# First projection tile behind each feed-forward block: chunk by chunk, on one half of PSUM

### What does this kernel compute?

```python
x = x + 0.5 * swiglu(rms_norm(x, g_ffn1[l]), w_ffn1_up[l], w_ffn1_down[l])
h = rms_norm(x, g_mix[l])
... h @ w_in_a          # layer 0: "ina"
x = x + mix @ w_out[l]
x = x + 0.5 * swiglu(rms_norm(x, g_ffn2[l]), w_ffn2_up[l], w_ffn2_down[l])
k, v = split(rms_norm(x, g_kv) @ w_kv)      # before layer 1: "kv"
... h @ w_in_b          # layer 1, behind its first feed-forward block: "inb"
```

### Which lines change?

The first tile of ina and kv, which went token tile by token tile with all 8 chunks in each, now goes chunk by chunk with all five token tiles in each (`natural_first`); inb's first tile went by chunks already. All three now wait for 15 down tiles instead of 16 before they begin; the 16th is waited for just before the norm's sums, which now stand behind the third chunk from the end, with the norm's spread one chunk later. The weights of that first tile are split one step earlier: on ScalarE before the last tile but one is awaited, on VectorE right behind the update of the last tile but one, ahead of the gained chunks 4 and 5.

```diff
@@ product
-                if norm is not None and k == 3:
+                if norm is not None and k == chunks - 3:
+                    pe.wait_ge(S.down_done, sevens[2].down(16))
                     norm_sums_pe(pe, norm)
-                if norm is not None and k == 5:
+                if norm is not None and k == chunks - 2:
                     norm_spread_pe(pe, norm)
@@ natural_product loses ready= and norm=; new beside it:
+        def natural_first(pe, n, w_hi, w_lo, nth, norm, regions_free):
+
+            pe.wait_ge(S.lo_ready, n + 1)
+            last = None
+            for k in range(KD):
+                pe.wait_ge(S.nl_ready, 8 * nth + k + 1)
+                for t, at, rows in token_tiles():
+                    out = region(0)[0:rows, t // 2, (t % 2) * 256:(t % 2) * 256 + 256]
+                    for step, (w, a) in enumerate(((w_hi, act_hi), (w_hi, act_lo), (w_lo, act_hi))):
+                        last = pe.matmul(out, a[:, k, at:at + rows], w[:, k, :],
+                                         start=(k == 0 and step == 0 and t % 2 == 0), stop=(k == KD - 1 and step == 2),
+                                         skip_group_check=True)
+                if k == KD - 3:
+                    pe.wait_ge(*regions_free)
                     norm_sums_pe(pe, norm)
+                if k == KD - 2:
                     norm_spread_pe(pe, norm)
             last.then_inc(S.tile_done, 1)
@@ seven_act, last part
-                        if i == 3:
+                        if i == 2:
                             act.wait_ge(S.part_done, W.done(W.n - 2))
                             split_hi(act, BASE_FFN[q], 0)
                         act.wait_ge(S.down_done, W.down(tile + 1))
@@ seven_dve, last part
-                    if i == 3 and last_part and g is not None:
-                        split_lo(dve, BASE_FFN[q], 0)
                     dve.wait_ge(S.part_done, W.done(v + 2))
...
                     dve.tensor_tensor(x, x, work[:, 0:2 * TOK], ALU.add).then_inc(S.down_done, 1)
+                    if i == 2 and last_part and g is not None:
+                        split_lo(dve, BASE_FFN[q], 0)
                     if last_part and g is not None:
                         for k in (2 * i, 2 * i + 1):
                             gained_lo(dve, k, gains, nth)
@@ ina_pe (kv_pe and inb_pe alike, with sevens[1] and sevens[2])
-            pe.wait_ge(S.down_done, sevens[0].down(16))
+            pe.wait_ge(S.down_done, sevens[0].down(15))
...
-                    natural_product(pe, n, j, w_hi, w_lo, 256, ready=(S.nl_ready, 8 * nth), norm=norm)
+                    natural_first(pe, n, w_hi, w_lo, nth, norm, (S.down_done, sevens[0].down(16)))
```

More of the change, by code:

```diff
@@ L648, in token_tiles, with natural_product @@
             return [(t, t * P, P if t < 4 else NSA) for t in range(TT)]
-        def natural_product(pe, n, j, w_hi, w_lo, width, ready=None, norm=None):
+        def natural_product(pe, n, j, w_hi, w_lo, width):
             start_tile(pe, n, j)
@@ L656, in natural_product @@
                 for k in range(KD):
-                    if ready is not None and t == 0:
-                        pe.wait_ge(ready[0], ready[1] + k + 1)
                     for step, (w, a) in enumerate(((w_hi, act_hi), (w_hi, act_lo), (w_lo, act_hi))):
@@ L661, in natural_product @@
                                          start=(k == 0 and step == 0), stop=(k == KD - 1 and step == 2))
-                if norm is not None and t == 1:
+            last.then_inc(S.tile_done, 1)
+        def natural_first(pe, n, w_hi, w_lo, nth, norm, regions_free):
[11 more added lines that the diff above has]
+                    pe.wait_ge(*regions_free)
                     norm_sums_pe(pe, norm)
-                if norm is not None and t == 2:
+                if k == KD - 2:
                     norm_spread_pe(pe, norm)
@@ L2441, in kv_pe @@
         def kv_pe(pe, nth, norm):
-            pe.wait_ge(S.down_done, sevens[1].down(16))
+            pe.wait_ge(S.down_done, sevens[1].down(15))
             for t in range(6):
@@ L2446, in kv_pe @@
                     pe.wait_ge(S.rinv_kept, norm + 1)
-                natural_product(pe, BASE_KV + t, t % 2, w_hi, w_lo, 256, ready=(S.nl_ready, 8 * nth) if t == 0 else None,
-                                norm=norm if t == 0 else None)
+                if t == 0:
+                    natural_first(pe, BASE_KV, w_hi, w_lo, nth, norm, (S.down_done, sevens[1].down(16)))
+                else:
+                    natural_product(pe, BASE_KV + t, t % 2, w_hi, w_lo, 256)
             pe.wait_ge(S.k_ready, 3)
@@ L2546, in inb_pe @@
         def inb_pe(pe, nth, norm):
-            pe.wait_ge(S.down_done, sevens[2].down(16))
+            pe.wait_ge(S.down_done, sevens[2].down(15))
             for t in range(4):
```

### Where does the old version spend its time?

One profiled execution on the slowest core, in us unless ns is written; L12 is line 12 of the kernel. 1 busy time (PEld: TensorE's weight loads), 2 busy tenths in 40 slices (PEclk: granted clock), 3 DMA queues, 4 the chain that ended last, 5 costly groups with the idle time before them and its releaser, 6 DMA issues.

```text
span 2633.7 us, 42360 instructions
## 1 busy us (share of the span) xinstructions
PE 2475.6 (94%) x18035; PEld 2335.3 (89%) x18035; DVE 1750.7 (66%) x2239; ACT 1006.0 (38%) x1419; POOL 100.4 (4%) x205
## 2 busy tenths in 40 slices
PE   6999999899989799999998999999898979999998
PEld 6999999899756599999998999999886559999998
DVE  7878778683354338787785487786843735877867
ACT  6424334443122325343343343342424644433422
POOL 1000000000111100000000100000101020000000
PEclk8999999999988789999999899999997989999999
DMA  5233222222212221322222322323322052223232
GB/s 179 73 92 104 73 80 81 64 69 81 66 55 71 68 64 49 113 89 84 86 81 81 118 82 79 98 71 107 120 73 77 1 175 65 89 77 92 71 107 69
DMA packets 292368, 221.99 MB, mean 84 GB/s; under 512 B 14665, under 2 KB 284257, under 8 KB 292180
## 3 DMA queue, kind: packets, MB, share of 16 engines
q1 hardware_dynamic: 283028, 185.84, 23.6%
q0 software_dynamic: 9152, 33.43, 3.9%
HBM read 206.78 MB, written 12.45 MB: 83 GB/s over the span
## 4 chain that ended last, share of the span: by engine, by line
PE 61%; DVE 26%; issue 5%; DMA 4%; ACT 4%; SPq 1%; DVEq 0%; ACTq 0%
PE psum L1306 19%; PE psum L634 10%; PE psum L1242 10%; PE psum L660 7%; DVE wlo L1075 6%; DMA raw<-in_w_ffn_up 4%; PE psum L2653 1%; DVE raw L1094 1%; DVE raw L1092 1%; DVE mixed L1411 1%; DVE raw L1089 1%; PE psum L1926 1%; DVE hs_lo L1415 1%; PE psum L1228 1%; DVE work L1544 1%
## 5 line engine op out<-in xcount | busy, mean ns | idle before, releaser
L1070 ACT ACTIVATE whi<-raw 128x1024 fp32r<-128x1024 f32 (+2 forms) x424 | 409.0, 974 | 721.7 <-PE psum L1306 336.1
L1075 DVE TENSOR_TENSOR wlo<-raw,whi 128x1024 fp32r<-128x1024 f32 (+2 forms) x424 | 474.0, 1119 | 159.6 <-ACT whi L1070 159.3
L1242 PE MATMUL psum<-act_hi,whi 128*128 128x288 f32 x1040 | 307.4, 296 | 6.1 <-DVE wlo L1075 6.1
L1242 PE MATMUL psum<-act_lo,whi 128*128 128x288 f32 x1040 | 306.0, 294 | 0.0
L1242 PE MATMUL psum<-act_hi,wlo 128*128 128x288 f32 x1040 | 305.9, 294 | 0.0
L1306 PE MATMUL psum<-hs_hi,whi 128*128 128x288 f32 x1408 | 302.6, 296 | 2.3 <-DVE hs_lo L1415 2.3
L1306 PE MATMUL psum<-hs_hi,wlo 128*128 128x288 f32 x1408 | 302.0, 295 | 0.0
L1306 PE MATMUL psum<-hs_lo,whi 128*128 128x288 f32 x1408 | 302.0, 295 | 0.0
L1242 PE MATMUL psum<-bx_hi,whi 128*128 128x288 f32 x960 | 287.0, 299 | 6.5 <-DVE wlo L1075 3.2
L1242 PE MATMUL psum<-bx_hi,wlo 128*128 128x288 f32 x960 | 284.9, 297 | 0.0
L1242 PE MATMUL psum<-bx_lo,whi 128*128 128x288 f32 x960 | 281.2, 293 | 0.0
(11 more groups left out here) (463 smaller groups left out, 4796.2 us busy)
## 6 DMA issues: line engine op xcount, KB each, us to landing
raw<-in_w_ffn_up SPq DMA_DIRECT2D x352, 256.0 KB, 3.7
raw<-in_w_ffn_down SPq DMA_DIRECT2D x96, 384.0 KB, 3.1
raw<-in_w_ffn_down SPq DMA_DIRECT2D x32, 256.0 KB, 2.7
raw<-in_w_out SPq DMA_DIRECT2D x16, 512.0 KB, 4.4
raw<-in_w_in_a SPq DMA_DIRECT2D x14, 512.0 KB, 4.7
raw<-in_w_in_a SPq DMA_DIRECT2D x16, 384.0 KB, 3.9
raw<-in_w_kv SPq DMA_DIRECT2D x12, 512.0 KB, 4.2
vpg<-in_cache_v POOLq DMA_DIRECT2D x16, 384.0 KB, 4.1
```

The source lines that it names most:

```text
L1070: act.activation(hi_slots[W.slot[v]][:, 0:n], raw_q[quarter][:, 0:n], ACT.Copy).then_inc(S.part_hi, 1)
L1075: dve.tensor_tensor(lo_slots[W.slot[v]][:, 0:n], raw_q[quarter][:, 0:n], hi_slots[W.slot[v]][:, 0:n].bitcast(F32), ALU.subtract).then_inc( ...
L1242: last = pe.matmul(psum[:, bank + s, 0:HALF], w[:, k, s, :], a[name][:, k, :], start=(k == 0 and step == 0), stop=(k == QD - 1 and step == 2))
```

### What were the times without the change?

| | |
|---|---|
| median of 3 runs | 2640.55 us (2631.76 to 2641.08) |
| span of the profiled execution | 2633.7 us |
| TensorE busy | 2475.6 us, 94% of the span |
| VectorE busy | 1750.7 us, 66% |
| ScalarE busy | 1006.0 us, 38% |
| mean granted TensorE clock | 0.955 of full speed |
| projection tiles behind ina and kv blocks, L660 | 1440 matmuls from 467.4 us on |

### What happened to the run time?

New time over old: 0.9886, so faster.

| | before | with the change |
|---|---|---|
| median, runs | 2636.16 us, 4 (2629.95 to 2641.08) | 2601.54 us, 4 (2597.24 to 2613.78) |
| span of the profiled execution | 2633.7 us | 2595.6 us |
| TensorE busy | 2475.6 us, 94% | 2460.7 us, 95% |

The ratio is 0.9886, with a 95% interval of 0.9864 to 0.9907: 2636.16 us less 30.1 us (24.5 to 35.9). The two medians differ by 34.6 us, which lies inside that interval. The two spans differ by more, 38.1 us, as the profiled execution with the change was the fastest of its four.

What follows compares the result with a forecast made beforehand. TensorE's path, bound by its matmuls, was to shorten by 7.3 us of wait and about 2 us of clock, about 9 us a block, 27 us for three: 2640.55 less 27, 2613.5 us, range 2603 to 2624.

Steps and rivals of the forecast that it cites:

- 7.3 us of wait and about 2 us of clock in each block: First projection tile behind each feed-forward block: TensorE's 8.0 us wait shrinks to about 0.7, and the clock stays up.
- TensorE's clock falls in the pause and costs a second time: First tile after the pause starts at half clock; a pause of 0.7 us should leave it up, about 2 us more.
- the other side: Early split on VectorE stops TensorE in mid-tile and keeps its clock low: 2.3 us lost in each block, about 2647 us.
- the norm's spread, now one chunk behind its sums, may wait 0.5 us in the third block: Third feed-forward block, first tile behind it: the spread, moved closer to its sums, may wait some 0.5 us.

### Why was the prediction right, and where it was not?

**The main cause, shown.** The first projection tile behind each of three feed-forward blocks used to wait 8.03 us for VectorE's last update of x_t and now waits 0.67 us for the split of its weights, and runs at full clock from its start. From the end of the last down product to the end of that tile, the time falls from 26.7 to 17.4 us (ina), from 26.3 to 17.4 (kv), and by 9.15 us in inb: 27.3 us in all. Of it some 22 us are the start (3 times 7.36) and 5.3 us the shorter tiles (18.66 to 16.74, 18.30 to 16.75, and 1.8 in inb). The runs say 30.1 us, with an interval of 24.5 to 35.9.

**Forecast: 7.3 us of wait and about 2 us of clock in each block, 27 us for three. Right.** It came from laying VectorE's durations end to end. The early split was to end near 460.1 (460.19 measured), chunks 4 and 5 by 463.2 (463.11), the last update near 466.1 (465.84), with TensorE asking for the last chunks only after 471 (471.17). Of VectorE's remaining work only inb's norm (below) reached TensorE.

**Forecast: TensorE's clock falls in the pause and costs a second time. Right, a little over-sized.** With the wait filled with extra matmuls and the start left late, the granted clock stayed at 1.00 and the three tiles took 4.3 us less, and would have taken 4.9 less but for 0.6 us in which they then waited for chunk 7. With the split put back late, the same chunk order took 18.28, 18.31 and 22.21 us, the first part of it at the lowered clock, where the changed kernel took 16.74, 16.75 and 20.36: 5.0 us. So the clock term is 4.3 to 5.0 us for three blocks, not 6. The two levels are 0.50 and 1.00 of the full clock, 1.2 and 2.4 GHz. The Trainium skill ("TensorE: Matmul & The Clock Gate", Part 1) states these two levels and that an idle TensorE falls back to the lower; the traces agree, with 0.50 from 465 to 470 us before and 1.00 there with the change.

**Not forecast: how much the parts need each other.** With only the split moved, the tile still waits for the last update of x_t: 6.3 us of wait, 4.6 us gained in three blocks. With only the chunk order and the early release, it waits for the late split: 5.2 us of wait, 8.8 us gained. Together they give 27.3, twice the sum of 13.4, since the start is the later of two releases, and either one alone still leaves a pause in which the clock falls. inb shows the early release by itself: with chunk order and early split but without it, inb gained 2.1 us instead of 9.15. The order by chunks is needed too: with the early start and split but ina and kv in token order, TensorE stopped for 4.4 us at chunk 6 in the first token tile, the clock fell, and of 18.2 us in ina and kv only 1.2 were left.

**Forecast for the other side: the split, now ahead of chunks 4 to 7, makes TensorE stop in mid-tile, and 2.3 us is lost in each block. It did not happen** in chunk order, where 60 matmuls on chunks 0 to 3 (48 in inb) cover it. With ina and kv in token order, where only 18 matmuls stand ahead of chunk 6, TensorE did stop in mid-tile and the clock fell, but even then the two tiles ended 1.2 us earlier than before and nothing was lost.

**Forecast: the norm's spread, now one chunk behind its sums, may wait 0.5 us in the third block. Right:** it took 1.32 us there against 1.06 elsewhere, 0.3 us.

**The weak step is the level from which the 27 us were taken.** 2640.55 less 27 gave 2613.5 with a range down to 2603, and the median came to 2601.54, 12.0 us lower and 1.5 us below the range. That 2640.55 was the median of three runs; with a fourth it was 2636.16, which is 4.4 of the 12.0 us. The other 7.6 us are the step from the forecast 27 to the 34.6 us between the two medians, and the interval of 24.5 to 35.9 us holds both. 28 further runs of the kernel before had a median of 2628.87, and 27.3 less than that is 2601.6. That fits, but the changed kernel did not run beside those 28, so that the level is all of the miss is likely and not shown.

The same scatter is in the traces. All that lies outside the three tiles took 2550.5 us before and 2539.7 with the change, which looks like a further gain of 10.8 us; but in the four kernels with a part of the change, or with the wait filled, it took 2540.3 (only the split moved), 2551.9 (split put back), 2538.3 (token order) and 2541.9 us (wait filled). It was longest in one that gained 8.8 us in the tiles and shortest in one that gained 10.4, so it does not follow the gain. What it follows is the granted clock. Outside the three tiles TensorE stood idle for 131 to 135 us in all six executions, but it was busy there for 2416.5 and 2416.9 us in the two long ones (before, and split put back) and for 2406.8 to 2408.3 us in the other four. Of that busy time 177 us lay under the lower clock in each of the two, and 153 to 162 us in the four. So some 9 of the 11 us between them are the same matmuls at the lower clock. Why one execution has more of it than another was not settled.

### What carries over to other kernels?

Where an engine waits at a seam between two stages, list every release that its first instruction needs and lay the durations of the engine that gives them end to end: moving one release gains only up to the next, here 4.6 and 8.8 us alone and 27.3 together. Run the first tile in the order in which its inputs come, so that what is ready (60 matmuls, 7 us) covers what is still being made; the same early start in the other order was worth 1.2 us of 18.2. Count a pause of TensorE twice, as the wait and as the slower matmuls behind it: the pauses of 4.4 to 8.0 us here cost both, the one of 0.7 us only itself. Take a forecast's base from more than three runs when it is told as a time. Where chunk order leaves two accumulation groups open in one bank, as here, only the first of them may carry the start flag: the Trainium skill ("PSUM — Partial Sum Buffer", "PSUM: the matmul accumulator") states that a second one in the same bank and quadrant makes the first group's next matmul overwrite its partial sum, which no run here shows.

### What was not expected of the hardware?

The moment at which the granted clock fell differed between executions that had stopped TensorE at the same place, near 459.3 us. From 462 to 464 us it was 0.50 before, 0.74 with only the split moved, and still 1.00 with the split put back late. So the low clock's cost in one first tile can differ from one execution to the next: kv's tile, with the same matmuls in the same order, took 18.30 us before (1396.73 to 1415.03, mean granted clock 0.91) and 19.29 us with only the split moved (1392.56 to 1411.85, 0.85).

Mixer A, from the end of ina's first tile to the output product, which no variant touches, took 447.6, 443.4, 447.5, 450.3, 443.4 and 449.8 us in the six traces (before, changed, split moved alone, split put back, token order, wait filled). A single trace of this program can't show a gain of under about 7 us there.
